# Prologue, gather and last pair of a hybrid decoder layer with 32 experts on one core

### What is the reference?

```python
h = rmsnorm(x, g_mix_norm)                     # x * rsqrt(mean(x*x) + EPS) * g
q, k, v, xr, yr = split(h @ w_in)              # w_in (1024, 1792)
attn = window_attention(rope(rmsnorm(q)), rope(rmsnorm(k)), v, sinks)
hseq = rglru(causal_conv(xr))
rnn = gelu(yr) * hseq
mixed = concat([rmsnorm(attn, g_attn_out), rmsnorm(rnn, g_rnn_out)])
x = x + mixed @ w_out                          # w_out (1024, 1024)
xn = rmsnorm(x, g_ffn_norm)
top_vals, top_idx = top_k(xn @ w_router + b_router, 4)
gates = softmax(top_vals)
# for each expert e and its tokens:
hh = xn @ w_gu[e] + b_gu[e]                    # w_gu[e] (1024, 2048)
g, up = minimum(hh[:, 0::2], 7), clip(hh[:, 1::2], -7, 7)
y = ((up + 1) * (g * sigmoid(1.702 * g))) @ w_dn[e] + b_dn[e]
x = x + gate * y                               # scattered back to the tokens
```

### Which lines change?

- The rows of x are transposed as they are; the norm's factor of each token is spread over the partitions by three matmuls with ones, and multiplied in where the block is copied out of PSUM. The squares of x are taken in the order 0, 2, 1.
- The squares of the attention and recurrent outputs are added over the channel blocks on GpSimd, so that the mean takes three matmuls in place of twelve. ScalarE squares the recurrent output before it scales it.
- The output weights go into places 2 and 3 of the ring and are loaded at the start; the first expert's pieces 2 and 3 are loaded after the output products that used the places.
- Rows are gathered in quarters of 256 columns; the sample's rows, kept as four groups of 32 partitions, by a matmul for each group. The order of logits, counts and gathers before the first pair is another, and so are PSUM banks. The first gate-up waits for each half of its tokens by itself, and slot sums and gate transposes come behind it.
- In the last pair both gate-up products come first, then both down products, with the weights loaded in that order and the last piece in two halves; the prompt's output is stored in halves of rows.

```diff
-PLACE = ((6, 7), (0, 5))
+PLACE = ((6, 7), (4, 5))
...
+        actT_last = g_sb.rearrange("p (j t) -> p j t", j=4)
...
+        w_out = [slot[3 - half].rearrange("p (c n) -> p c n", c=NC) for half in range(2)]
...
-            for i in range(4):
-                load_first(i)
-
-            sp.wait_ge(S["proj"], 14)
             for g in range(2):
-                sp.dma_start(w_out[64 * g:64 * g + 64, 0:NC, :],
+                sp.dma_start(w_out[0][64 * g:64 * g + 64, :, :],
                              a["w_out"][0, 256 * g:256 * g + 256, :].rearrange("(c d) n -> d c n", d=HD)
                              ).then_inc(s_wout, 16)
-            sp.dma_start(w_out[:, NC:KT, :],
-                         a["w_out"][0, DG:D, :].rearrange("(c p) n -> p c n", p=P)).then_inc(s_wout_r, 16)
+            sp.dma_start(w_out[1], a["w_out"][0, DG:D, :].rearrange("(c p) n -> p c n", p=P)).then_inc(s_wout_r, 16)
+            for i in range(2):
+                load_first(i)
+
+            sp.wait_ge(S["proj"], 14)
+            for odd in range(2):
+                for n in range(2):
+                    sp.dma_start(b_gu[odd][32 * n:32 * n + 2, :], bgu_v[n][2 * odd:2 * odd + 2, :]).then_inc(s_bgu[odd], 16)
+            sp.dma_start(tokens, a["tokens"][:, :]).then_inc(s_tok, 16)
+            sp.dma_start(bias_dn, a["b_down"][0]).then_inc(s_tok, 16)
...
+            sp.wait_ge(S["out_a"], 5)
+            load_first(3)
             sp.wait_ge(S["out_r"], 5)
-            for odd in range(2):
-                for n in range(2):
-                    sp.dma_start(b_gu[odd][32 * n:32 * n + 2, :], bgu_v[n][2 * odd:2 * odd + 2, :]).then_inc(s_bgu[odd], 16)
-            sp.dma_start(tokens, a["tokens"][:, :]).then_inc(s_tok, 16)
-            sp.dma_start(bias_dn, a["b_down"][0]).then_inc(s_tok, 16)
+            load_first(2)
...
+            for i, (odd, j) in enumerate(LAST_PAIR, (E - 2) * PIECES):
+                sp.wait_ge(m_used, i - SLOTS + 1)
+                if i < E * PIECES - 1:
+                    load_piece(i % SLOTS, E - 2 + odd, j)
+                else:
+                    src = w_dn[E * FF - 4 * P:E * FF, :].rearrange("(p t) n -> p t n", t=4)
+                    dst = slot[i % SLOTS].rearrange("p (t n) -> p t n", t=4)
+                    sp.dma_start(dst[:, 0:2, :], src[:, 0:2, :]).then_inc(s_slot[i % SLOTS], 16)
+                    sp.dma_start(dst[:, 2:4, :], src[:, 2:4, :]).then_inc(s_last, 16)
...
+            def sum_squares(n, sq, sqs):
+
+                pool.wait_ge(S["sq_o"], n)
+                then(pool.tensor_tensor(sq[:, 0:2, :], sq[:, 0:2, :], sq[:, 2:4, :], ALU.add))
+                then(pool.tensor_tensor(sq[:, 0, :], sq[:, 0, :], sq[:, 1, :], ALU.add))
+                then(pool.tensor_copy(sqs.rearrange("p (j s) -> p j s", s=NS),
+                                      sq[:, 0, None, NP_:T].to_broadcast([P, P // NS, NS])), "sum_o")
+
+            sum_squares(3, sq_a, sq_as)
+            sum_squares(4, sq_r, sq_rs)
...
-            for j in range(4):
-                r = slice(32 * j, 32 * j + 32)
-                then(pool.tensor_tensor(xn_row[r, 2, 256 * j:256 * j + 256], xq[r, :], gf_q[r, :], ALU.mult), "xw")
+            then(pool.tensor_tensor(xnq, xq[:, :], gf_q, ALU.mult), "xw")
...
+            act.wait_ge(S["rb_mm"], 1)
+            then(act.activation(rb, ps[:, 7, 0:T], ACT.Copy), "rb_cp")
...
-                then(dve.tensor_scalar(hT[:, kt, :], ps[:, (kt + (kt > 4)) % 2, 0:T], gm[:, kt:kt + 1], None, ALU.mult),
-                     "ht_cp")
+                then(dve.scalar_tensor_tensor(out=hT[:, kt, :], in0=ps[:, (kt + (kt > 4)) % 2, 0:T], scalar=gm[:, kt:kt + 1],
+                                              in1=rb, op0=ALU.mult, op1=ALU.mult), "ht_cp")
...
-                    mm = pe.matmul(ps[:, n % 2, P * i:P * i + ROWS[i]], x_row[r, i, P * kt:P * kt + P],
-                                   diag_x[i][r, 0:ROWS[i]], start=True, stop=True)
+                    pe.wait_ge(s_x[i], 16)
+                    mm = transpose(ps[:, n % 2, P * i:P * i + ROWS[i]], x_row[r, i, P * kt:P * kt + P], ROWS[i])
...
+            order = [0, 1, 2, 3, 4, None, 5, 6, 7]
+            h_block(0, 0)
+            h_block(1, 1)
+            pe.wait_ge(s_zero, 5)
             pe.wait_ge(S["diag"], NT)
-            order = [0, 1, 2, 3, 4, None, 5, 6, 7]
-            for n in range(len(order) + 1):
-                if n < len(order):
-                    if n >= 2:
-                        pe.wait_ge(S["ht_cp"], n - 1)
+            for i in range(NT):
+                r = slice(0, ROWS[i])
+                mm = pe.matmul(ps[:, 7, P * i:P * i + ROWS[i]], ones_t[r, :], diag_x[i][r, 0:ROWS[i]], start=True, stop=True)
+            mm.then_inc(S["rb_mm"], 1)
...
-                    for c in range(NC):
-                        lhs = sqs[:, c, :] if i == 2 else sq[:, c, P * i:P * i + P]
-                        mm = pe.matmul(ps[:, 1, col + i:col + i + 1], lhs, cc("mean"), start=(c == 0), stop=(c == NC - 1))
+                    lhs = sqs if i == 2 else sq[:, 0, P * i:P * i + P]
+                    mm = pe.matmul(ps[:, 1, col + i:col + i + 1], lhs, cc("mean"), start=True, stop=True)
...
             out_half(0, 0, oT, 0, 2, "out_a")
-            pe.wait_ge(S["sq_o"], 3)
+            out_half(0, 1, oT, 0, 3, "out_a")
+            pe.wait_ge(S["sum_o"], 1)
             mean_squares(sq_a, sq_as, 0, "ms_o")
-            out_half(0, 1, oT, 0, 3, "out_a")
             out_half(1, 0, oT, 0, 4, "out_a")
...
             logits(0)
+            logits_sample()
             pe.wait_ge(S["xmid"], 3)
             x_transposes_f(1, 0, 2)
             out_half(1, 1, yg, 1, 3, "out_r")
-            logits_sample()
...
-            def gather_tile(half, i):
-
-                return pe.matmul(ps[:, 5 * half, :], oneh[:, i, :], xn_row[:, i, 512 * half:512 * half + 512],
+            def gather_tile(j, i):
+
+                return pe.matmul(ps[:, QBANK[j], 0:256], oneh[:, i, :], xn_row[:, i, 256 * j:256 * j + 256],
                                  start=(i == 0), stop=(i == 1))
 
+            def gather_sample(j):
+
+                r = slice(32 * j, 32 * j + 32)
+                return pe.matmul(ps[:, QBANK[j], 0:256], oneh[r, 2, :], xnq[r, :], start=False, stop=False)
+
             count_before(0)
+            count_before(1)
             pe.wait_ge(S["xmid"], 4)
             x_transposes_f(1, 1, 3)
-            count_before(1)
-            logits(1)
             pe.wait_ge(S["st_cp"], 3)
             pe.wait_ge(S["xn"], 1)
             pe.wait_ge(m_oh, 1)
-            gather_tile(0, 0)
-            gather_tile(1, 0)
+            for j in range(4):
+                gather_tile(j, 0)
+            logits(1)
             pe.wait_ge(S["xn1"], 1)
             pe.wait_ge(m_oh, 2)
-            gather_tile(0, 2)
-            gather_tile(1, 2)
+            for j in range(4):
+                gather_sample(j)
             count_before(2)
+            pe.wait_ge(S["xn1"], 2)
+            pe.wait_ge(m_oh, 3)
+            for j in range(4):
+                mm = gather_tile(j, 1)
+                if j % 2:
+                    mm.then_inc(m_xg, 1)
...
+            def gather():
+
+                for j in range(4):
+                    gather_tile(j, 0)
+                for j in range(4):
+                    gather_sample(j)
+                for j in range(4):
+                    mm = gather_tile(j, 1)
+                    if j % 2:
+                        mm.then_inc(m_xg, 1)
...
+                    if first and kt % 4 == 0:
+                        pe.wait_ge(m_xT, kt // 4 + 1)
                     if kt % 2 == 0:
-                        w = landed(r, x, kt // 2, over)
+                        w = landed_last(odd, kt // 2) if last else landed(r, x, kt // 2, over)
...
-                pe.wait_ge(m_xT, p * 2 + 2)
-                gate_up(p, r, x, over)
+                if not biases:
+                    pe.wait_ge(m_xT, p * 2 + 2)
+                gate_up(p, r, x, over, first=biases)
                 if biases:
+                    pe.wait_ge(m_oh, 4)
+                    slot_sums()
+                    for i in range(NT):
+                        mm = transpose(ps[0:E, 0, P * i:P * i + ROWS[i]], gate_cols[0:ROWS[i], i, 0:E], ROWS[i])
+                    mm.then_inc(S["gt_tr"], 1)
...
+            def down_last(odd, h, lhs, bank):
+
+                w = landed_last(odd, GU + h)
+                for j in range(4):
+                    if odd and h and j == 2:
+                        pe.wait_ge(s_last, 16)
+                    for n in range(2):
+                        mm = pe.matmul(ps[64 * n:64 * n + 64, bank, :], lhs[:, j, 64 * h:64 * h + 64],
+                                       w[:, 1024 * j + 512 * n:1024 * j + 512 * n + 512],
+                                       start=(h == 0 and j == 0), stop=(h == 1 and j == 3))
+                mm.then_inc(m_used, 1)
+
+            def pair_last():
+
+                p = PAIRS - 1
```

(117 more changed lines are left out.)

114 lines of the change are left out of this document (57 added, 57 removed).

### Where does the old version spend its time?

The page is one execution under the profiler, slowest core; times in us unless marked ns, Lnnn a source line. Parts: engine busy times, 40 slices in busy tenths (PEclk is TensorE's granted clock), DMA queues, the critical chain, the costliest instruction groups (busy, mean ns, idle before and its releaser), DMA issues.

```text
span 1117.5 us, 12869 instructions
## 1 busy us (share of the span) xinstructions
PE 1062.6 (95%) x4987; PEld 429.5 (38%) x4987; DVE 323.7 (29%) x653; ACT 152.3 (14%) x284; POOL 53.6 (5%) x85
## 2 busy tenths in 40 slices
PE   5999988999999999999999999999999999999996
PEld 4676453343333343433332333333333333233322
DVE  1482569113131313131313131313131312213132
ACT  1145331010101010101010101010101101010100
POOL 4063020000000000000000000000000000000000
PEclk9999888899999999999999999999999999999998
DMA  9906327699999999999999999999999999999991
GB/s 334 382 17 180 151 103 308 287 425 429 427 428 427 427 429 427 429 429 427 429 428 427 428 429 428 427 428 428 428 428 428 428 428 430 427 428 428 426 427 72
DMA packets 33020, 421.75 MB, mean 377 GB/s; under 512 B 4466, under 2 KB 4962, under 8 KB 8398
## 3 DMA queue, kind: packets, MB, share of 16 engines
q1 hardware_dynamic: 31486, 418.34, 89.2%
q0 software_dynamic: 1264, 2.75, 0.8%
q10 hardware_dynamic: 240, 0.25, 0.1%
HBM read 420.06 MB, written 2.33 MB: 378 GB/s over the span
## 4 chain that ended last, share of the span: by engine, by line
PE 67%; DMA 28%; DVE 3%; issue 1%; ACT 0%; SPq 0%; DVEq 0%; ACTq 0%
DMA ring<-in_w_gate_up_dram 26%; PE ps L1563 24%; PE ps L1589 15%; PE ps L1493 8%; PE ps L1216 3%; PE ps L1192 3%; PE ps L1605 3%; PE ps L1390 3%; PE ps L1571 2%; PE ps L1219 2%; DMA regA<-in_w_out_dram 1%; PE ps L1540 1%; PE ps L1202 1%; DMA x_row<-in_x_prompt_dram 1%; PE ps L1408 0%
## 5 line engine op out<-in xcount | busy, mean ns | idle before, releaser
L1563 PE MATMUL ps<-ring,regA 128*64 128x512 f32 x1536 | 341.5, 596 | 22.4 <-DMA ring<-in_w_gate_up_dram 22.3
L1563 PEld LDWEIGHTS ps<-ring,regA 128*64 128x64 f32 x1536 | 108.6, 137 | 249.9 <-issue 203.8
L1589 PE MATMUL ps<-ring,regA 128*64 128x512 f32 x768 | 173.4, 601 | 0.1
L1142 DVE TENSOR_SCALAR regA<-ps 128x512 f32<-128x512 f32 x32 | 22.1, 691 | 422.2 <-PE ps L1571 422.2
L683 ACT ACTIVATE regA<-regA 128x512 f32<-128x512 f32 x32 | 20.2, 630 | 675.2 <-DVE regA L1142 675.2
L1156 DVE COPY regA<-ps 64x512 f32<-64x512 f32 x64 | 44.1, 688 | 205.2 <-PE ps L1589 204.2
L1589 PEld LDWEIGHTS ps<-ring,regA 128*64 128x64 f32 x768 | 53.1, 138 | 106.6 <-issue 98.7
L1493 PE MATMUL ps<-regA 128*128 128x512 f32 x192 | 88.5, 610 | 0.0
L1605 PE MATMUL ps<-regA 128*128 128x512 f32 (+1 forms) x136 | 69.2, 634 | 0.0
L1563 PE MATMUL ps<-regX,regA 128*64 128x512 f32 x256 | 58.0, 595 | 0.5 <-DMA regX<-in_w_gate_up_dram 0.2
L1563 PE MATMUL ps<-regA 128*64 128x512 f32 x256 | 57.6, 592 | 0.0
(11 more groups left out here) (280 smaller groups left out, 717.3 us busy)
## 6 DMA issues: line engine op xcount, KB each, us to landing
ring<-in_w_gate_up_dram SPq DMA_DIRECT2D x96, 2048.0 KB, 29.8
ring<-in_w_down_dram SPq DMA_DIRECT2D x48, 2048.0 KB, 34.3
regX<-in_w_gate_up_dram SPq DMA_DIRECT2D x16, 2048.0 KB, 29.9
regA<-in_w_gate_up_dram SPq DMA_DIRECT2D x16, 2048.0 KB, 29.2
regA<-in_w_down_dram SPq DMA_DIRECT2D x8, 2048.0 KB, 34.0
regX<-in_w_down_dram SPq DMA_DIRECT2D x8, 2048.0 KB, 35.4
regA<-in_w_in_dram SPq DMA_DIRECT2D x8, 896.0 KB, 12.2
regA<-in_w_out_dram SPq DMA_DIRECT2D x2, 1024.0 KB, 10.5
```

Of the source, the lines that this page charges most:

```text
L1142: dve.tensor_scalar(g_sb, gu[:, 0::2], LIMIT, None, ALU.min).then_inc(m_g, 1)
L1563: mm = pe.matmul(ps[64 * h:64 * h + 64, 1 + n, :], xT[:, kt, 64 * odd:64 * odd + 64], w[:, c:c + 512], start=(kt == 0), stop=False)
L1589: mm = pe.matmul(ps[64 * n:64 * n + 64, 4, :], actT[:, j, 64 * h:64 * h + 64], w[:, 1024 * j + 512 * n:1024 * j + 512 * n + 512], start=(h ...
```

### What were the times without the change?

| | before |
|---|---|
| profiled execution, its time | 1119.43 us |
| its span in the profile | 1117.5 us |
| TensorE busy | 1062.6 us (95%) |
| VectorE, ScalarE, GpSimd busy | 323.7, 152.3, 53.6 us |
| moved by DMA | 421.75 MB, mean 377 GB/s |
| share of the chain that ended last | TensorE 67%, DMA 28%, VectorE 3% |
| GB/s in the first ten of 40 equal slices | 334 382 17 180 151 103 308 287 425 429 |
| GB/s in the last three | 426 427 72 |
| eight transposes of 128x128 (L1192) at 140.73 us | 1.09 us |

### What happened to the run time?

The changed kernel takes 1111.38 us, the median of four runs (1109.79 to 1112.16), beside 1120.88 us for the kernel before, now the median of four as well: a ratio of 0.99, 95% interval 0.9859 to 0.9942. That is 9.5 us less, where 18 were forecast. The profiled execution took 1111.7 us. The profile before came from a quick execution, of 1119.43 us; the other runs of that kernel took 1119.91 us and more.

The account below looks back on a forecast made before the run. The expert weight stream was taken as bound by bytes at 428 GB/s, its start set by the chain in front; 1121 less 11 (front) less 7.5 (end) gave about 1102 us, predicted 1103, between 1095 and 1112 us.

Parts of the forecast that it names:

- Faster by over 1%: Whole kernel: chance 0.82 of this outcome, beside 0.14 for within 1% and 0.04 for slower by over 1%.
- Bound by bytes from the first down product on: Expert weight stream from about 207 us: DMA engines full at 428 GB/s, so TensorE savings inside it are worth nothing.
- Pieces 2 and 3 landing late, the way to a slower kernel: First gate-up: two pieces of 4.9 us arrive late, eating the front gain, with no tail gain; about 1126 us.
- The front, forecast at 11 us: Chain before the expert stream: shortened work on TensorE, ScalarE and VectorE starts the stream earlier, together 11 us.
- the 1 us at the first mean of squares: Front: the first mean of squares lies beside ScalarE work, which loses about 1 us.
- The blocks of x: Front: transposes at 0.4 us replace 0.92 us blocks, about 4 us over eight, plus 1 us without waiting for diagonals.
- The shorter means of squares: Front: the second, 2.73 us, is cut to three matmuls, saving about 2.3 us; the first concerns about 1 us.
- Sample logits, counts and gathers in another order: Before the first pair: the sample's logits and count, at 164.83 us behind gather matmuls, come earlier, about 3 us.
- The last pair, forecast at 7.5 us: Kernel's end: with gate-ups first, the 8.7 us from last down products to copies shrinks, 7.5 us saved.
- half a piece: Last pair: only half of one down piece, about 1.8 us of matmuls, stands behind the last weight bytes.
- one copy fewer: Kernel's end: one of two 0.7 us copies after the down products goes.

Follow-up runs that it names:

- the front of the change alone: The changed kernel with the last pair, the order of its loads and the stores as before the change: 1115.36 us beside 1122.25, ratio 0.9928.
- three waits filled: Changed kernel with throw-away matmuls ahead of the score products, ahead of the recurrent output product and behind the last down product, overflow count read early: 1109.84 us.

### Why the prediction had the direction and twice the size

**Main cause.** The kernel is faster because the stream of expert weights starts earlier and because its end is shorter, and the two add up. With the front of the change alone the kernel took 1115.36 us against 1122.25 (6.9 us less); with the new last pair alone 1117.84 against 1121.71 (3.9 us less); with both 1111.38 against 1120.88. In the traces the span is the moment of the first load that waits for the first down product, plus 911 us with the old last pair (910.8 and 911.2) or 907.5 with the new one (907.0 to 907.7 in five of six kernels). The gain is half of the forecast because the chain in front had won 1.95 us at 137 us, where the forecast's terms up to there make 8.3, and because the new last pair gave back behind its copies 2.25 us of the 5.3 that it had won.

**The range held narrowly.** The time lies 0.6 us inside the upper end of 1095 to 1112 us. Faster by over 1% was given 0.82; by the medians it is 0.8%, and the interval of the ratio has 1% inside it.

**Bound by bytes from the first down product on: right, up to the last pieces.** The DMA engines moved 428 GB/s before and after, and inside the stream the faster gather brought nothing: with it and the old last pair, 911.2 us follow that load, without it 910.8. TensorE's saved time became idle time, 453 us busy of 480 in place of 459.

**Pieces 2 and 3 landing late, the way to a slower kernel: did not happen.** The first gate-up began at 167.39 us, after a wait of 0.21 us for ScalarE's copy of its tokens, and its 64 matmuls ran through in 13.95 us without a wait for weights. The price that the forecast set on this way, about 1126 us, does not follow from its terms: 1121 less 11 and plus two times 4.9 is 1120.

**The front, forecast at 11 us, was the first mis-sized term.** It brought 6.9 us by the times and 3.8 to 6.4 by the traces, as two executions of the old front started the stream 1.8 us apart. The listed gains (5, 1, 2.3 and 3 us) make 11 only if the 1 us at the first mean of squares counts as won.
- The blocks of x were put at 5 us. The end of that part came 3.7 us earlier, of which the unscaled transposes are 1.75 us: with the blocks scaled again it came 1.75 us later (1.1 to 2.8 us by all traces). The forecast set the three matmuls with ones (1.71 us) and the wait for their copy nowhere against the gain. The other 2.0 us came from the earlier first block and were not forecast. Then the score products took 4.55 us in place of 2.89 and 1.7 us of the lead were gone; the old front had 4.55 in another execution.
- The shorter means of squares were put at 1 and 2.3 us, and the matmuls of the second did shrink from 2.73 to 0.72 us. But TensorE, now ahead, waited 4.94 us for ScalarE (1.1 us of it because ScalarE now squares the recurrent output, at 121.51 us, before it scales it), the granted clock stood at 0.57 of 2.4 GHz over the next 7 us, and the output product in front of the mean took 6.71 us in place of 3.70. With five throw-away matmuls in that wait the clock was 1.00, the product took 3.70 us and the stream started 2.4 us earlier. This is the step that failed: time saved on TensorE ahead of a wait was counted as time saved on the chain, at a clock taken as given.
- Sample logits, counts and gathers in another order were put at 3 us, and the number came out: the chain was 1.95 us ahead at 137 us and 4.9 at 161 us. The reason is only in part the forecast's. The second logits, the same 16 matmuls, took 1.87 us in place of 3.62, at a granted clock of 1.00 in 153 to 158 us; before, it was 0.77 in 150 to 165 us. With three waits filled the same order had slow logits again (3.46 us), and 2.5 us of the lead were lost between 136 and 161 us.

**The last pair, forecast at 7.5 us, was the second.** It is worth 3.1 to 3.8 us by the spans and 3.9 by the times. From the stream's start to the copies of the last down product it saves 5.3 us (900.5 to 895.2), where matmuls were put at 6.9: the last wait for weights ended at 1090.09 us, for the piece before the last, and 7.1 us of matmuls followed it, not the 1.8 us of half a piece. The last pieces came slowly: from 1090 us on the DMA engines moved 47 GB/s and less. The product with the piece before the last is no longer slow (3.65 us in place of 5.21), but the placing is instead: 5.33 us in place of 3.70. From the copies to the end 2.25 us were lost (10.34 to 12.59), where one copy fewer was to save 0.7. The placing started 2.07 us after the copies in place of 0.24. With the count of overflow blocks read before the last pair it started 1.26 us after them; as the gap is 1.62 to 2.11 us in four traces without that, the read is some 0.4 to 0.9 us. The rest, in which TensorE waits for nothing that the profile shows, stays open. It is not only the branch behind the read, as the kernel before had both at the same place and TensorE idled 1.69 us from its last down matmul to the placing, against 2.78 now. The instruction queues moved three packets between 1090 and 1104 us, and nothing shows whether TensorE waited for one. With matmuls filling the time behind the last down product and the early read, a gap of 1.73 us appeared behind the first placing of the prompt's rows instead.

**What is not settled.** That an idle TensorE lowers the clock for the work behind it is shown at the output product: 3.70 us in two traces with the wait filled, 6.37 to 6.71 in four without. It isn't shown that such time can be had for good: with three waits filled, the score products and the output product ran at full clock and the chain was 3.0 us ahead, but at the next gather and logits the clock then fell to 0.50 and 2.7 us were gone by the start of the stream; whether the filling brought that on is open, and the time, 1109.84 us, can't be told from 1111.38.

### What carries over to other kernels?

Where a stream is bound by bytes, measure the moment it starts for good and the time from there to the end; two numbers of each trace then split a change of many parts, and what was saved inside the stream drops out. A piece of work made shorter ahead of a wait only lengthens the wait, and the next matmuls may pay for it in clock, so price them at the slower level as one case. In the last stretch count everything behind the last wait, also the copies, branches and scalar reads, and allow for a slow stretch that is gone in one place to come back in a later one.

### What did the runs show of the hardware?

- The same code at the same wait ran at different clocks: the score products took 2.89 us in one execution of the old front and 4.55 in another, behind waits of 1.12 and 1.11 us. The stream started 1.8 us apart in these two executions, as much as one part of this change is worth.
- The granted clock fell to its lower level at places that differ between the kernels. It was 0.50, which is 1.2 GHz, all through 155 to 165 us with three waits filled; in the changed kernel it was 0.57 in 125 to 132 us and 0.53 in 158 to 163 us, and 1.00, which is 2.4 GHz, between these two. The Trainium skill, TensorE: Matmul & The Clock Gate, Part 1: The HAM clock gate, says that the throttled state is the default, released by activity, and that one kernel shows differing numbers of slow matmuls from run to run. By that the traces agree: 4.55 and 2.89 us for the same products, and 3.70 in place of 6.71 us where TensorE was kept busy.
- Behind the last copy the first placing started 1.62 to 2.11 us later in four traces where TensorE reads one word into a register and branches in between, and 1.26 us later with the read moved ahead. With the old last pair, and the same read and branch, it was 0.24 us; what makes the difference is open.
